# The two score maps of an attention head as 64-row matmuls on the two row halves of the array

## What was changed

`qz`, its zero fill on GpSimd and its copies on ScalarE are gone. The scores of a map are matmuls of 64 rows, from rows 0 to 63 or 64 to 127 of q and k, and the two maps alternate inside each 512-key half. TensorE waits before both maps until VectorE has read both maps of the item before. The split of `w_out` goes in the order 0, 4, 1, 5, 2, 6, 3, 7 at other steps, because q is now read until a head's scores are done; the wait of the output projection for the low parts goes from 4 to 7.

```diff
@@ -92,7 +92,6 @@
     yr = at("yr", A3, [P, T])
     junk = at("junk", A3, [P, D])
 
-    qz = at("qz", A2 + 16384, [P, 2, 2, T])
     pr = at("pr", A0 + 4096, [P, 3, 2, T])
     wT = at("wT", A0 + 10240, [P, 2, T])
     nd = at("nd", A2 + 14336, [P, T])
@@ -271,8 +270,6 @@
         qk_rms = sem("qk_rms")
         qk_done = sem("qk_done")
         v_evac = sem("v_evac")
-        qz_ready = sem("qz_ready")
-        qz_zeroed = sem("qz_zeroed")
         s_done = sem("s_done")
         s_biased = sem("s_biased")
         s_nmax = sem("s_nmax")
@@ -350,7 +347,8 @@
         tpos = {s: n for n, s in enumerate(tslots)}
         Y_STEPS = [NB * (hh + 1) + Y_AT + 3 for hh in range(NM - 1)]
 
-        WOUT_AT = [2 * NB + 2 + n for n in range(4)] + [2 * NB + 6, 2 * NB + 7, 3 * NB + 2, NI + 1]
+        WOUT_ORDER = [0, 4, 1, 5, 2, 6, 3, 7]
+        WOUT_AT = [2 * NB + 2, 2 * NB + 3, 2 * NB + 5, 2 * NB + 6, 3 * NB + 2, 3 * NB + 3, NI, NI + 1]
         Y_SPLIT_AT = [3 * NB + 4, 3 * NB + 6]
 
         def unit_columns(u):
@@ -486,20 +484,20 @@
             nc.gpsimd.iota(ndt[:], pattern=[[-1, T]], base=T - P, channel_multiplier=1,
                            allow_small_or_imprecise_dtypes=True).then_inc(nd_raw, 1)
             pool.wait_ge(nd_raw, 1)
-            nc.gpsimd.memset(qz[:], 0.0).then_inc(qz_zeroed, 1)
-            pool.wait_ge(qz_zeroed, 1)
-
-            def wout_low(kk):
-                pool.wait_ge(wout_hi, kk + 1)
+
+            def wout_low(at_):
+                kk = WOUT_ORDER[at_]
+                pool.wait_ge(wout_hi, at_ + 1)
                 nc.gpsimd.tensor_tensor(wol[kk][:], wout[:, kk, :], woh[kk][:].bitcast(F32), ALU.subtract).then_inc(wout_lo, 1)
-                pool.wait_ge(wout_lo, kk + 1)
+                pool.wait_ge(wout_lo, at_ + 1)
 
             for hh in range(NM):
-                for kk in ((), (0, 1), (2, 3, 4, 5, 6), (7,))[hh]:
-                    wout_low(kk)
+                for at_ in ((), (), (0, 1, 2, 3, 4), (5, 6))[hh]:
+                    wout_low(at_)
                 pool.wait_ge(o_ms, hh + 1)
                 nc.gpsimd.tensor_tensor(oss[:, hh % 2, :], oss[:, hh % 2, :], phalf[:], ALU.pow).then_inc(o_pow, 1)
                 pool.wait_ge(o_pow, hh + 1)
+            wout_low(KD - 1)
 
             nc.gpsimd.memset(ysb[:], 0.0).then_inc(pad_ready, 1)
             pool.wait_ge(pad_ready, 1)
@@ -678,14 +676,6 @@
                 if b == 0:
                     act.wait_ge(om_ready, NM)
                 A(v[:, b, :], ps[:, b % 4, :], ACT.Copy).then_inc(v_evac, 1)
-                if b == 2:
-
-                    act.wait_ge(qk_done, 4 * NM)
-                    act.wait_ge(qz_zeroed, 1)
-                    for hh in range(2):
-                        for cc in range(2):
-                            sl = slice(64 * cc, 64 * cc + 64)
-                            A(qz[sl, hh, cc, :], q[sl, hh, :], ACT.Copy).then_inc(qz_ready, 1)
             def wout_high(kk):
                 A(woh[kk][:], wout[:, kk, :], ACT.Copy).then_inc(wout_hi, 1)
 
@@ -713,24 +703,16 @@
                     t_out("y", Y_STEPS.index(t))
 
                 if t in WOUT_AT:
-                    kk = WOUT_AT.index(t)
-                    act.wait_ge(qz_ready, 2 * NM)
+                    kk = WOUT_ORDER[WOUT_AT.index(t)]
                     act.wait_ge(wout_landed, 16 * 7)
-                    if kk >= NM:
-                        act.wait_ge(s_done, 2 * NB * (kk - NM + 1))
+                    act.wait_ge(s_done, 2 * NB * (kk % NM + 1))
                     wout_high(kk)
                 if t in Y_SPLIT_AT:
                     act.wait_ge(lru_ready, NM)
-                    act.wait_ge(s_done, 2 * NB * (NM - 1))
                     y_high(0, Y_SPLIT_AT.index(t))
                 if t < NI:
                     hh, i = item(t)
                     w = P * (i + 1)
-                    if t % NB == 1 and 1 <= hh < NM - 1:
-                        act.wait_ge(s_done, 2 * NB * hh)
-                        for cc in range(2):
-                            sl = slice(64 * cc, 64 * cc + 64)
-                            A(qz[sl, (hh + 1) % 2, cc, :], q[sl, hh + 1, :], ACT.Copy).then_inc(qz_ready, 1)
                     act.wait_ge(s_nmax, t + 1)
                     for cc in range(2):
                         A(pr[:, t % 3, cc, 0:w], pr[:, t % 3, cc, 0:w], ACT.Exp, scale=slope[hh],
@@ -1338,14 +1320,16 @@
                 if t < NI:
                     hh, i = item(t)
                     w = P * (i + 1)
-                    pe.wait_ge(qz_ready, 2 * hh + 2)
-                    for cc in range(2):
-                        if t >= 1:
-                            pe.wait_ge(s_biased, 2 * (t - 1) + cc + 1)
-                        for s in range(0, w, HALF):
-                            last = mm_(ps[:, 2 * cc + s // HALF, 0:min(HALF, w - s)], qz[:, hh % 2, cc, i * P:(i + 1) * P],
-                                       k[:, hh, s:min(w, s + HALF)], start=True, stop=True)
-                        last.then_inc(s_done, 1)
+                    if t >= 1:
+                        pe.wait_ge(s_biased, 2 * t)
+                    for s in range(0, w, HALF):
+                        for cc in range(2):
+
+                            rows = slice(64 * cc, 64 * cc + 64)
+                            last = mm_(ps[:, 2 * cc + s // HALF, 0:min(HALF, w - s)], q[rows, hh, i * P:(i + 1) * P],
+                                       k[rows, hh, s:min(w, s + HALF)], start=True, stop=True)
+                            if s + HALF >= w:
+                                last.then_inc(s_done, 1)
                 if t in Y_STEPS:
                     transposed("y", Y_STEPS.index(t))
                 u = t - 4
@@ -1361,7 +1345,7 @@
                 if t == NI + 3:
 
                     pe.wait_ge(lru_ready, NM)
-                    pe.wait_ge(wout_lo, NM)
+                    pe.wait_ge(wout_lo, KD - 1)
                     pe.wait_ge(s_biased, 2 * NI)
                     projected(0, 0)
                 if 0 <= t - 2 < NI:
```

## What the kernel has to compute

```python
SEQ = 1024; Q_BLOCK = 128; CHUNK = 64; N_HEADS = 4; HEAD_DIM = 64; V_DIM = 128

def diff_attention(q, k, v, lam, slopes):        # q, k: (b, SEQ, head, c = 2, HEAD_DIM)
    ...
    for blk in range(S // Q_BLOCK):
        q0 = blk * Q_BLOCK
        q1 = q0 + Q_BLOCK
        ...
        s = jnp.einsum('bqhcd,bkhcd->bhcqk', qb, kb) * scale
        ...
        bias = jnp.where(allowed[None], -slopes[:, None, None] * dist[None], NEG_BIG)
        p = jax.nn.softmax(s + bias[None, :, None], axis=-1)
        w = p[:, :, 0] - lam * p[:, :, 1]
        outs.append(jnp.einsum('bhqk,bkhe->bqhe', w, vb))
    return jnp.concatenate(outs, axis=1)
```

## Where the time went without the edit

| what | us |
|---|---|
| device time, median of 3 runs | 1061.91 |
| lowest and highest run | 1057.58, 1062.45 |
| span of the profiled execution (the only time given of it) | 1060.7 |
| first to last score matmul starts (L1346) | 295.0 to 429.8 |
| first output-projection matmul (L1317) starts | 442.75 |
| the four ScalarE copies of q into `qz` inside the stage (L733), 1.048 each | 4.2 |

### One profiled run, no edit

One profiled execution on the slowest core, in us unless ns is written; L12 is line 12 of the kernel. 1 busy time (PEld: TensorE's weight loads), 2 busy tenths in 40 slices (PEclk: granted clock), 3 DMA queues, 4 the chain that ended last, 5 costly groups with the idle time before them and its releaser, 6 DMA issues.

```text
span 1060.7 us, 13596 instructions
## 1 busy us (share of the span) xinstructions
PE 966.1 (91%) x4415; PEld 766.5 (72%) x4416; DVE 657.4 (62%) x886; ACT 498.6 (47%) x669; POOL 127.2 (12%) x137
## 2 busy tenths in 40 slices
PE   5999999998989878899985799999999999899993
PEld 4877767776846656688875688888888888777772
DVE  6655549769058797632226657456745667888772
ACT  7366663232246555432224135434543457766740
POOL 0000000001000051200000113132212221211111
PEclk9999999999999999999995799999999999999996
DMA  7111112110060000233324576687669769999942
GB/s 253 41 40 40 40 40 60 40 37 4 1 221 1 1 1 1 90 149 120 120 89 168 199 243 185 201 300 250 181 208 309 236 182 376 371 376 368 354 131 40
DMA packets 85381, 160.88 MB, mean 152 GB/s; under 512 B 11966, under 2 KB 32483, under 8 KB 85347
## 3 DMA queue, kind: packets, MB, share of 16 engines
q1 hardware_dynamic: 78146, 134.22, 35.2%
q0 software_dynamic: 7200, 26.22, 10.4%
HBM read 138.39 MB, written 22.02 MB: 151 GB/s over the span
## 4 chain that ended last, share of the span: by engine, by line
PE 71%; DVE 15%; issue 6%; ACT 4%; DVEq 1%; DMA 1%; POOL 0%; SPq 0%; ACTq 0%; POOLq 0%
PE ps L1447 29%; PE ps L1222 17%; PE ps L1317 8%; DVE wlo L1138 5%; PE ps L1303 4%; PE ps L1346 3%; DVE pr L986 2%; PE ps L1431 2%; PE ps L1382 1%; PE ps L1334 1%; ACT pr L736 1%; PE ps L1258 1%; PE ps L1358 1%; DVE ysb L1163 1%; DMA xs_a<-in_x 1%
## 5 line engine op out<-in xcount | busy, mean ns | idle before, releaser
L1138 DVE TENSOR_TENSOR wlo<-raw,whi 128x1024 fp32r<-128x1024 f32 x192 | 225.1, 1223 | 50.8 <-issue 37.1
L779 ACT ACTIVATE whi<-raw 128x1024 fp32r<-128x1024 f32 x192 | 197.6, 1057 | 69.7 <-PE ps L1447 49.1
L1447 PE MATMUL ps<-whi,xTh 128*128 128x512 f32 x384 | 154.3, 402 | 4.8 <-DVE xTl L1144 4.8
L1447 PE MATMUL ps<-whi,xTl 128*128 128x512 f32 x384 | 152.3, 397 | 0.0
L1447 PE MATMUL ps<-wlo,xTh 128*128 128x512 f32 x384 | 151.4, 394 | 0.0
L1222 PE MATMUL ps<-hnTh,wih 128*128 128x512 f32 x256 | 109.2, 426 | 0.0
L1222 PE MATMUL ps<-hnTl,wih 128*128 128x512 f32 x256 | 101.9, 398 | 0.0
L1222 PE MATMUL ps<-hnTh,wil 128*128 128x512 f32 x256 | 101.7, 397 | 0.0
L1447 PEld LDWEIGHTS ps<-whi,xTh 128*128 128x128 f32 x384 | 72.8, 190 | 20.5 <-DVE xTl L1144 2.8
L1447 PEld LDWEIGHTS ps<-whi,xTl 128*128 128x128 f32 x384 | 73.0, 190 | 16.5
L1447 PEld LDWEIGHTS ps<-wlo,xTh 128*128 128x128 f32 x384 | 73.0, 190 | 15.8
(11 more groups left out here) (255 smaller groups left out, 1582.4 us busy)
## 6 DMA issues: line engine op xcount, KB each, us to landing
raw<-in_w_expert_gate SPq DMA_DIRECT2D x64, 512.0 KB, 5.5
raw<-in_w_expert_up SPq DMA_DIRECT2D x64, 512.0 KB, 5.7
raw<-in_w_expert_down SPq DMA_DIRECT2D x64, 512.0 KB, 7.5
wraw<-in_w_in SPq DMA_DIRECT2D x20, 512.0 KB, 3.8
wout<-in_w_out SPq DMA_DIRECT2D x1, 4096.0 KB, 13.8
xr<-in_x SPq DMA_DIRECT2D x8, 512.0 KB, 4.3
out_rows<-h SPq DMA_DIRECT2D x8, 512.0 KB, 2.9
hn_rows<-hn SPq DMA_DIRECT2D x8, 512.0 KB, 2.6
```

Of the source, the lines that this page charges most:

```text
L779: A(whi[NC * j + c][:].rearrange("p k n -> p (k n)"), raw[:, j, c, :], ACT.Copy).then_inc(hi_ready[j], 1)
L1138: V.tensor_tensor(wlo[NC * j + c][:].rearrange("p k n -> p (k n)"), raw[:, j, c, :], whi[NC * j + c][:].rearrange("p k n -> p (k n)").bitc ...
L1447: last = mm_(ps[:, bank, :], lhs[a][:, n, :], rhs, start=(n == 0 and a == 0 and w is whi), stop=(n == (KD, KD, KE)[j] - 1 and a == 1))
```

## Expected

The prediction took the attention stage (295 to 440 us) to be bound by TensorE and VectorE taking turns, neither full. Of 18.2 us of score waits it left a third, gaining 12: 1061.9 - 12 = 1050 us, range 1041 to 1063.

## Timing with the edit

New time over old: 0.9923, so faster.

The kernel took 1053.64 us (median of 4 runs, 1051.46 to 1055.45) against 1062.18 us before (1057.58 to 1062.59), a ratio of 0.9923 with a 95% interval of 0.9899 to 0.9948: about 8.5 us faster. The spans of the two profiled executions are 1060.7 and 1050.0 us.

A forecast was written before the change was run, and what follows sets the result against it.

The forecast's parts named there:

- The halves run side by side: Attention-stage score matmuls: the two row halves mostly overlap, a wide item holding TensorE about 1.8 us in place of 3.18.
- The scores hold TensorE some 40 us in place of 70.8: Attention stage: with the row halves mostly overlapping, all score matmuls hold TensorE for some 40 us in place of 70.8.
- The gain is two thirds of 18.2 us of waits for scores, 12 us: VectorE's waits for scores inside the attention stage, 18.2 us: a third is left to new waits, 12 us gained.
- The ceiling: VectorE's idle time in four windows of the attention stage, 25.6 us, taken as the most the stage can give.
- The joint wait and the exponentials eat a third: Attention stage: waiting until both maps are read, and VectorE waiting sooner for exponentials, take a third of the 18.2 us.
- The copies lie off the path, and the w_out order costs or gives about 1 us: ScalarE's q copies lie off the path; the new w_out split order costs or gives about 1 us at the stage's end.
- Without overlap the wait for both maps costs some 9 us more, 1071: Attention stage, opposite case: halves don't overlap and map 0 loses its head start, time about 1071 us; slower given 0.10.

## Afterwards

### Why the gain came, and why it was smaller than forecast

**The main cause.** The two row halves of the array work at the same time. With them, an item of 1024 keys holds TensorE for 1.99 us, where it took 3.60 before. With the same 64-row matmuls all on rows 0 to 63, and still without the copies of q, it takes 3.70 us, and the kernel took 1080.43 us in its one run, beside 1063.63 of the kernel before; part of that is a lower clock early in the stage. With the zero-padded 128-row matmuls and their copies put back the kernel took 1063.89 us, level with the 1063.23 us of the kernel before timed beside it, and the attention stage went from 137.8 to 151.0 us.

**"The halves run side by side": right.** I forecast 1.8 us in place of 3.18 for an item of 896 keys, and 1.77 us was measured. By the Trainium skill, in "TensorE: Matmul & The Clock Gate", section "Why this matters for your kernels", small-K matmuls on distinct row groups run concurrently; the trace agrees, with weight loads in pairs every 0.43 us. The same page of the Trainium skill says in "Part 3: Packing small matmuls — row/col tiling" that matmuls are "strict FIFO, no reordering". With all of map 0's matmuls ahead of map 1's in the program, that would leave an overlap only where the maps meet, yet the item of 1024 keys took 1.99 us as with alternating maps. Here the measurement decides: the two halves did not wait for each other's order. How the engine does this, the runs do not show.

**"The scores hold TensorE some 40 us in place of 70.8": right at full clock, measured 47.0.** The step left the clock out. After the change six score items run at the lower level (granted clock 0.50 to 0.56 in them): four of 768 keys took 2.74 to 2.93 us and two of 640 keys 2.5 us. At full clock such items take 1.56 us (in a kernel with an added matmul that fills TensorE's gaps) and 1.35 us (other items of the kernel after). Together the slow ones cost TensorE (2.81 - 1.56) + (2.93 - 1.56) + (2.74 - 1.56) + (2.82 - 1.56) + 2 x (2.5 - 1.35) = 7.4 us. Without this, the scores would have held it for 39.6 us.

**"The gain is two thirds of 18.2 us of waits for scores, 12 us": the mis-sized term.** The stage became 9.9 us shorter and the time about 8.5 us. The wait for scores inside the stage fell only from 47.1 - 28.9 = 18.2 us to 41.8 - 28.9 = 12.9 us, by 5.3 us and not by 12; in VectorE's waits after the change:

```profile
DVE pr L968 <- PE ps L1329: 41.8, 11, 28.9
DVE osb L979 <- PE ps L1342: 4.1, 2, 3.0
DVE ri L989 <- ACT pr L718: 1.6, 5, 0.8
```

VectorE still cannot begin map 0 of a wide item sooner (1.80 us after the first matmul against 1.72 before), because before the change map 0 ran alone and was done after half of the item; only map 1 comes earlier. The ceiling was off too: 25.6 us was VectorE's idle time up to 430 us, and up to the output projection it was 32.1. The rest of the 9.9 us is 2.8 us less of VectorE's other idle time and 1.8 us less busy time on VectorE, which does the same work. Some of its passes take longer in single places, and these places moved: the 32 passes on the row maxima (`nb`) took 10.2 us before and 7.2 after, the three 128x1024 products of the head outputs (`osb`) 3.7 and 5.8. All the long ones lie beside a w_out subtraction of GpSimd (after the change one of those products took 3.37 us where others took 1.22, while GpSimd ran three subtractions from 378.29 on). That the subtractions stretch them is argued from the times; no run shows it. By these two differences, 3.0 and 2.1 us, my estimate is that one profile's stage can be off by 2 or 3 us for this reason alone.

**"The joint wait and the exponentials eat a third": not borne out for the wait.** With a wait for each map in its place the kernel took 1052.87 us, against 1053.64 with the joint one, inside the spread of runs. So the part of the gain that is missing is not the joint wait's; no run prices the exponentials by themselves.

**"The copies lie off the path, and the w_out order costs or gives about 1 us": fits, in part by one profile.** Nothing waited for the four copies of q in the kernel before. After the change the chain of work that ended last has one high-part copy of w_out in it, 0.95 us at 426.23, near the end of the stage. No run changed the copies or the order alone: put together with the joint wait, the alternating order and the zero-padded matmuls, the new order made 1.0006 (0.9990 to 1.0022) of the kernel before.

**"Without overlap the wait for both maps costs some 9 us more, 1071": too high for the wait.** With matmuls that cannot overlap and the joint wait, the kernel with the zero-padded matmuls put back took 1063.89 against 1063.23 us, at most about 2 us more by its interval. The 16.8 us that the one-half kernel lost holds the lower clock too.

**Open.** What the lower clock costs in the time of the kernel. It fell more often after the change (mean 0.97 to 0.91 in the stage), and filling TensorE's gaps removed several of the falls (0.95), but that kernel took 1059.85 us, as the fillers cost time of their own.

### What to carry to other kernels

Two matmuls of 64 rows, one on partitions 0 to 63 and one on 64 to 127, ran at the same time here, while two on the same half took turns; the gain needed both halves to have work in flight, not a certain order between them. Size such a change by the engine that waits for the result: here TensorE was freed of 70.8 - 47.0 = 23.8 us and the kernel gained 8.5, since VectorE could not start its first pass earlier and kept its 114 us of work. An engine that gets shorter bursts may also lose granted clock, so read its clock stage by stage before counting its new durations at full speed.

### What the runs showed of the hardware that was not expected

- The order in the program did not matter for the overlap of the two halves: 1.99 us for an item of 1024 keys both with alternating maps and with one map's four records ahead of the other's in the program.
- After scores on row halves, the first weight load of the following 128-row product came late: in the kernel with the 64-row matmuls of map 0 ahead of those of map 1, `PEld L1342` (the weight load) sat idle 0.76 us, and the load started at 329.29, about when the scores end (327.36 + 1.99 = 329.35). Before the change, the load of the same product started at 329.93 while scores ran on to 329.50 + 1.02 = 330.52:

```profile
329.29 0.86 PEld L1342 LDWEIGHTS ps<-v,wT 128*128 128x128 f32 x7 [0.76 <-issue]
```

```profile
329.50 1.02 PE L1346 MATMUL ps<-k,qz 128*128 128x512 f32 x2
329.93 0.19 PEld L1358 LDWEIGHTS ps<-v,wT 128*128 128x128 f32 x1 [0.24 <-issue]
```

- TensorE busy for 29.39 of 31.32 us was granted 0.54 of full clock at the start of the stage with all scores on one row half. Why the clock stayed low there, with so little idle time, no run shows.
